# One line of modulation sums through two layers, not emptied at the borders of stages

## The diff under test

The sums leave `beside` and become one task in a new line, `steady`, which takes a step at each beat as the others do but which neither `settle` nor `drain` waits for. `mod_stages` lists their spacing: up to the last sum that has a context vector, one in two beats (as before); up to the last of layer 2, two in three beats (before: one in each beat, in layer 0's feed forward); those of layer 3, one in three beats (as before). The drains behind layer 0's mixer and behind layer 1's feed forward go, and an assertion says that the line is empty when layer 2 begins.

```diff
     def __init__(self):
-        self.order, self.after, self.beside = [], [], []
+        self.order, self.after, self.beside, self.steady = [], [], [], []
 
     def beat(self):
-        for line in (self.after, self.beside):
+        for line in (self.after, self.beside, self.steady):
             for task in list(line):
...
+def mod_stages():
+
+
+    first = list(range(EARLY_MODS, MODS_OF[0][-1] + 1))
+    second = list(range(MODS_OF[0][-1] + 1, LAST_CTX_MOD + 1))
+    third = list(range(LAST_CTX_MOD + 1, MODS_OF[2][-1] + 1))
+    yield from one_each([("mod", m) for m in first + second], 1)
+    yield [("row_load",)]
+    yield from ([], [], [], [("row",)])
+    for n in range(0, len(third), 2):
+        yield [("mod", third[n])]
+        yield [("mod", m) for m in third[n + 1:n + 2]]
+        yield []
+    yield from one_each([("mod", m) for m in MODS_OF[3]], 2)
+
+
 def stage_order():
     w = Weave()
     w.order.append(("start",))
     w.order += [("mod", m) for m in range(EARLY_MODS)]
-    later = list(range(EARLY_MODS, MODS_OF[0][-1] - KT + 1))
-    w.beside.append(one_each([("mod", m) for m in later], 1))
+    w.steady.append(mod_stages())
     first_mixer(w, 0)
-    w.drain()
-    rest = list(range(MODS_OF[0][-1] - KT + 1, MODS_OF[2][-1] + 1))
-    n = rest.index(LAST_CTX_MOD) + 1
-    w.beside.append(in_turn(*(
-        one_each([("mod", m) for m in rest[:n]], 1), [[("row_load",)], [], [], [("row",)]],
-        one_each([("mod", m) for m in rest[n:]], 0))))
     feed_forward(w, 0)
-    w.beside.append(one_each([("mod", m) for m in MODS_OF[3]], 2))
     first_mixer(w, 1)
     w.beside.append(iter([[("tables",)]]))
     w.order.append(("rel", 2))
     feed_forward(w, 1)
-    w.drain()
     for layer in (2, 3):
+        assert not w.steady
         second_mixer(w, layer)
```

## What the kernel has to compute

```python
def adaln(cvec, w, b, n):
    m = jax.nn.silu(cvec) @ w[:, : n * D_MODEL] + b[: n * D_MODEL]
    return jnp.split(m, n, axis=-1)
...
        cmod = adaln(c_ctx, w_mod[l], b_mod[l], 2 if last else 6)
        hc = modulate(rms_norm(x_ctx, norm1_g[l]), cmod[0], cmod[1])
...
        sh1, sc1, g1, sh2, sc2, g2 = [m[:, None, :] for m in adaln(c, w_mod[l], b_mod[l], 6)]
        hl = modulate(rms_norm(x_lat, norm1_g[l]), sh1, sc1)
...
        x_lat = x_lat + g1 * mixer_merge(pa, o, pc, P, lam_init)
        h2 = modulate(rms_norm(x_lat, norm2_g[l]), sh2, sc2)
        x_lat = x_lat + g2 * conv_ffn(h2, P)
```

## Where the time went without the edit

| | |
|---|---|
| time, median of 3 runs | 2465.84 us (2463.75 to 2466.05) |
| the profiled execution | 2459.3 us, span 2458.0 us |
| granted TensorE clock, mean | 0.901 |
| TensorE matmuls busy | 2021.2 us, 82% of the span |
| VectorE busy | 1621.8 us, 66% |
| ScalarE busy | 910.1 us, 37% |
| GpSimd busy | 272.0 us, 11% |
| chain that ended last, by engine | PE 48%, DVE 31%, DMA 9%, ACT 7%, issue 4% |
| of it, the sums (line 1314) and their loads | 8% and 8% |

### Profiler output for the unedited kernel

The page is one execution under the profiler, slowest core; times in us unless marked ns, Lnnn a source line. Parts: engine busy times, 40 slices in busy tenths (PEclk is TensorE's granted clock), DMA queues, the critical chain, the costliest instruction groups (busy, mean ns, idle before and its releaser), DMA issues.

```text
span 2458.0 us, 30002 instructions
## 1 busy us (share of the span) xinstructions
PE 2021.2 (82%) x12004; PEld 1715.0 (70%) x12004; DVE 1621.8 (66%) x2760; ACT 910.1 (37%) x1517; POOL 272.0 (11%) x335
## 2 busy tenths in 40 slices
PE   5867658998788777840799999889899899898998
PEld 4645426676566566630699888677899887677998
DVE  3999666887677678764866647555645656647455
ACT  1422441432123133330355444443444444443443
POOL 0010000122122101001022011000121010000220
PEclk8988768999999888875799999899899899999999
DMA  7322101345766523335245634224455443233554
GB/s 299 112 94 86 69 18 69 136 160 191 259 234 228 189 96 134 117 104 195 99 174 183 203 108 154 78 82 148 155 187 185 152 143 109 79 119 127 183 173 135
DMA packets 70203, 354.24 MB, mean 144 GB/s; under 512 B 7472, under 2 KB 11952, under 8 KB 47536
## 3 DMA queue, kind: packets, MB, share of 16 engines
q1 hardware_dynamic: 43424, 255.32, 29.6%
q0 software_dynamic: 26640, 97.01, 11.3%
HBM read 351.24 MB, written 1.05 MB: 143 GB/s over the span
## 4 chain that ended last, share of the span: by engine, by line
PE 48%; DVE 31%; DMA 9%; ACT 7%; issue 4%; SPq 1%; DVEq 0%; POOL 0%; ACTq 0%
PE psum L758 13%; PE psum L760 13%; PE psum L759 13%; DVE sb_mod_scratch L1314 8%; DMA sb_modring<-w_modT 8%; DVE r_ring L1290 3%; ACT sb_hi L976 3%; PE psum L801 3%; PE psum L785 3%; DVE sb_tmp L1408 2%; DVE sb_tmp L1440 2%; DVE sb_tmp L1354 1%; ACT sb_tmp L1229 1%; PE psum L817 1%; DVE sb_cols L1692 1%
## 5 line engine op out<-in xcount | busy, mean ns | idle before, releaser
L758 PE MATMUL psum<-r_h_hi,sb_hi 128*128 128x256 f32 (+1 forms) x2608 | 846.3, 325 | 78.9 <-DVE r_h_lo L1346 43.3
L1290 DVE TENSOR_TENSOR r_ring<-sb_ring,sb_hi 128x1024 fp32r<-128x1024 f32 (+3 forms) x490 | 550.9, 1126 | 482.6 <-ACT sb_hi L976 481.9
L760 PE MATMUL psum<-r_h_hi,r_ring 128*128 128x256 f32 (+1 forms) x2608 | 815.0, 312 | 0.0
L759 PE MATMUL psum<-r_h_lo,sb_hi 128*128 128x256 f32 (+1 forms) x2480 | 769.7, 310 | 0.0
L976 ACT ACTIVATE sb_hi<-sb_ring 128x1024 fp32r<-128x1024 f32 (+3 forms) x490 | 477.2, 976 | 579.8 <-PE psum L760 507.9
L758 PEld LDWEIGHTS psum<-r_h_hi,sb_hi 128*128 128x128 f32 x2608 | 508.9, 195 | 164.3 <-issue 69.7
L760 PEld LDWEIGHTS psum<-r_h_hi,r_ring 128*128 128x128 f32 x2608 | 509.0, 195 | 27.2
L759 PEld LDWEIGHTS psum<-r_h_lo,sb_hi 128*128 128x128 f32 x2480 | 483.7, 195 | 25.3 <-issue 3.8
L1314 DVE SCALAR_TENSOR_TENSOR sb_mod_scratch<-sb_modring,sb_crow 128x1024 f32<-128x1024 f32 x224 | 291.9, 1303 | 122.4 <-DMA sb_modring<-w_modT 113.0
L758 PE MATMUL psum<-r_arena,sb_hi 128*128 128x256 f32 (+1 forms) x704 | 223.1, 317 | 34.3 <-DVE r_ring L1290 18.7
L759 PE MATMUL psum<-r_arena,sb_hi 128*128 128x256 f32 (+1 forms) x704 | 221.0, 314 | 0.0
(11 more groups left out here) (230 smaller groups left out, 2195.7 us busy)
## 6 DMA issues: line engine op xcount, KB each, us to landing
sb_ring<-w_stream SPq DMA_DIRECT2D x176, 1024.0 KB, 4.8
sb_modring<-w_modT POOLq DMA_DIRECT2D x176, 512.0 KB, 3.6
sb_ring<-w_stream SPq DMA_DIRECT2D x64, 704.0 KB, 4.0
sb_arena<-w_mod SPq DMA_DIRECT2D x8, 512.0 KB, 12.8
sb_ring<-w_stream SPq DMA_DIRECT2D x4, 912.0 KB, 4.5
sb_ring<-w_stream SPq DMA_DIRECT2D x4, 768.0 KB, 4.2
sb_ring<-w_stream SPq DMA_DIRECT2D x4, 640.0 KB, 3.9
sb_mix<-w_modT POOLq DMA_DIRECT2D x4, 512.0 KB, 12.1
```

The lines of the kernel that those rows point to most:

```text
L758: mm(m.now[:, 0:n], hi[:, k, :], z_hi, start=begin, stop=False)
L759: mm(m.now[:, 0:n], hi[:, k, :], z_lo, start=False, stop=False)
L760: i = mm(m.now[:, 0:n], lo[:, k, :], z_hi, start=False, stop=end)
L1290: tt(rounded, plain, m.high(grp).bitcast(F32), ALU.subtract).then_inc(*lows.inc("lo", t))
```

## On the chip

Run time went down by 4.4%.

The kernel after takes 2355.62 us (median of 4 runs, 2352.48 to 2356.85), against 2464.8 us before in the same session: a ratio of 0.9556, with an interval of 0.9539 to 0.9572. That is 109 us less. Its profiled execution has a span of 2353.5 us and a mean granted clock of 0.916.

The account below looks back on a forecast made before the run. TensorE was taken to bound the four layers except where a border holds it: 2465.8 - 76 - 4 - 35 - 5 + 20 + 2, about 2368 us; predicted 2370 us, range 2344 to 2398 us.

Parts of the forecast that it names:

- The tail in layer 1's mixer: Layer 1's first mixer: 30 waiting sums of layer 3, emptied in one go with TensorE at rest, go; 76 us gained.
- 4 for the clock: Layer 1's first mixer: perhaps 4 us more gained, as the clock shows 0.50 in the stretch where the sums were emptied.
- The cost in the feed forward: Layer 1's feed forward: half of layer 3's waiting sums move there, where VectorE has idle time; 2 us lost.
- Layer 0's feed forward: Layer 0's feed forward, before with one sum per half product: 40 us gained, 35 from waits and 5 from the clock.
- TensorE's wait for low parts: Layer 0's feed forward: TensorE waits 21.3 + 16.4 us for low parts VectorE makes behind the sums' loads; 35 us gained.
- GpSimd's parts of the hidden values: Layer 0's feed forward: TensorE's wait for these parts was put at nothing, so no gain was counted.
- matmuls slowed by the clock: Layer 0's feed forward: matmuls that the clock slows get faster; 5 us gained.
- The spacing: Layer 0's feed forward: three half products, at least 24 matmuls of 0.41 us, last 10 us, twice what two sums need.
- The 16 double sums: End of layer 0's mixer: about 15 sums for both vectors, 38 us of VectorE, move in, some on the chain; 20 us lost.
- Loads, not sums: Layer 0's feed forward: VectorE waited 64.2 us for loads of the sums, and TensorE for low parts behind them.

## Looking back

### Why the prediction was right, and which terms were too small

The prediction was 2370 us and the range 2344 to 2398; 2355.6 us lies inside, 14 us below the likeliest case. The main cause of the outcome is that TensorE waits far less for sums that wait for their loads. In two places GpSimd's two buffers could not supply VectorE, and VectorE, which works in order, kept TensorE from its operands: 76 us at rest in layer 1's mixer, which went, and 57.2 us of waiting for VectorE's and GpSimd's low parts in layer 0's feed forward, of which 10.5 stayed. With the unemptied line for layer 3's sums alone the kernel took 2409.5 us, 54 us less than before; with the old spacing of one sum a beat (a beat follows each half product) put back in layer 0's feed forward, the kernel after took 2403.5 us, 48 us more.

*The tail in layer 1's mixer* was put at 76 us and 4 for the clock, against 2 us in layer 1's feed forward. The mixer fell by 74.4 us, from 311.6 to 237.2. The mechanism was right: TensorE had nothing to do from 1090 to 1166 us, and the sums had nothing to do with what TensorE waited for. Of the 4 us for the clock 2.4 came (TensorE was busy 173.9 us in this stretch before, 171.5 after). The cost in the feed forward was sized too small: 8.5 us, and with 22 sums in it instead of 16, 14.1 us. It is 0.5 to 0.6 us for a sum, not nothing, though VectorE is busy for only 159 of the 212 us there.

*Layer 0's feed forward* is where the forecast was off: 40 us were counted, 63.3 measured (467.9 to 404.6 us). Of TensorE's wait for low parts 35 us were counted, and 31.1 came. The terms that failed are the two others: GpSimd's parts of the hidden values were put at nothing, and 15.6 us came; matmuls slowed by the clock were put at 5, and TensorE's busy time fell by 16.2. The sizing went by one window, from 614 us on, and by one wait. The window left out the border at 573 to 582 us. The row read for the sizing even named 7.3 us of waiting for GpSimd, and they were not counted; over the whole stretch this wait was 15.6 us and went to nothing. The granted clock of the stretch was 0.94 of 2.4 GHz before and 0.97 after; at the first border, from 576 to 596 us of the kernel before, it was 0.74.

GpSimd issues the loads of the sums and also makes the low parts of the hidden values, in order; a load that waits for its buffer holds the hidden values up behind it. The timelines of before (start us, us, engine, line, operation [idle before, releaser]), of ScalarE, GpSimd and TensorE:

```profile
576.62 0.63 ACT L1169 ACTIVATE r_arena<-sb_tmp 128x512 fp32r<-128x512 f32 x1 [0.75 <-DVE sb_tmp L1569]
```

```profile
579.50 0.54 POOL L1744 DMA_DIRECT2D sb_modring<-w_modT  x1 [4.87 <-DVE sb_mod_scratch L1314]
580.05 1.59 POOL L1769 TENSOR_TENSOR r_arena<-sb_tmp,r_arena 128x512 fp32r<-128x512 f32 x1
```

```profile
572.74 0.39 PE L759 MATMUL psum<-r_arena,sb_hi 128*128 128x512 f32 x1
572.98 0.40 PE L760 MATMUL psum<-r_arena,r_ring 128*128 128x512 f32 x1
581.70 0.79 PE L758 MATMUL psum<-r_arena,sb_hi 128*128 128x512 f32 x1 [8.33 <-POOL r_arena L1769]
```

ScalarE was done with the part at 577.25 us, and GpSimd came to it at 580.05, behind a load that had waited 4.87 us for a sum: 2.8 of TensorE's 8.33 us. The rest lies ahead of that: VectorE took a double sum from 569.89 to 573.76 us before it came to this hidden value.

The spacing was argued with a slip. Three half products of the down product, at the least 24 matmuls of 0.41 us, were said to last 10 us, twice what two sums need. But 0.4 us is the length of one matmul, and matmuls overlap: in the lines above they start 0.24 us apart. By these starts an estimate for 24 is 5.8 us, little more than the 5.1 us that two sums with their loads took in layer 1's tail, and beside the weights the loads took longer (4.9 us at the median). So in the down product the new spacing is not wide enough: VectorE still waits there (26.5 us for loads from 586 to 660 us), and the 10.5 us of waiting that are left to TensorE are all in it. In the gate and value products, whose half products have 12 matmuls each, the wait for low parts went from 22.9 us to nothing.

*The 16 double sums* were booked as a cost only, 20 us at the end of layer 0's mixer. That cost was about right: 22.5 us between the two traces, 15.6 against a run in which these sums were held back and the order in the mixer was that of before. But they also left the feed forward, where they made VectorE and GpSimd late at the first border, and they pulled the whole line 14 sums ahead, so that it was past layer 2's sums when the feed forward ended. With them held back, the kernel took 2376.7 us, 21 us slower than with them moved: 25 us lost in the feed forward and 11 in layer 1 for 15.6 won in the mixer. That the third condition row, loaded at the same border, was behind this was tried and is not so: with it moved away, the kernel still took 2376.7 us. How the 25 us divide among the double sums at the border and the later end of the line is shown by the waits alone (8.3 us for GpSimd at the border, 9.9 at the end), and no run took them apart. Nor are double sums needed for a wait at that border: with one single sum in each half product it was 6.9 us.

*Loads, not sums.* That the loads and not VectorE's 1.3 us for a sum make one sum a beat too dense was argued from a wait of 64 us, and the runs bear it out: with one sum a beat and the loads of layer 2's sums cut to an eighth, layer 0's feed forward took 415.1 us instead of 449.6, while the sums stayed as long. What makes the 10.5 us that still part it from 404.6 stays open.

That the sum came within 14 us is in part luck: in the traces, 23 us counted too little in layer 0's feed forward stand against 17 counted too favourably elsewhere (5.6 in layer 1's mixer, 6.5 in its feed forward, 2.5 in layer 0's mixer, 2.2 in layers 2 and 3). The gains of the runs cannot be added up, since the stretches share the line: a sum that is early in one is missing in the next.

### What to carry to other kernels

Background work that is to be spread needs its own clock: a line that no border empties, and a spacing wide enough that each load has landed before its consumer reaches it, sized by the starts of the matmuls and not by their lengths, and for the shortest products that the line runs beside. Count a moved piece twice, as a cost where it lands and as relief where it leaves, and look in every queue it passes through, the one that issues its loads as well. Size a wait over the whole stretch with all its borders, not over the slice in which it is easiest to see.

### What the runs showed of the hardware

A load of 512 KB issued by GpSimd took 3.5 us (median, 1095 to 1160 us of the kernel before) where no weights moved, and 4.9 us (median) beside the stream of weights, 600 to 700 us of the kernel after; one of 64 KB beside that stream still took 2.3 us. The Trainium skill, page "DMA: Bandwidth & Descriptors", section "Anatomy of one DMA — SWDGE (gpsimd) path", gives a fixed 2.0 us and 436 GB/s, by which an estimate is 3.2 us for the large load and 2.15 for the small one. The 3.5 and 2.3 us agree within a tenth; the 4.9 us lie half above, and the measured times are the ones used here.

A sum beside GpSimd's subtraction was about twice as long. The timeline of the kernel before (start us, us, engine, line, operation), of GpSimd and of VectorE:

```profile
570.09 1.30 POOL L1769 TENSOR_TENSOR r_arena<-sb_tmp,r_arena 128x512 fp32r<-128x512 f32 x1
```

```profile
569.89 2.60 DVE L1314 SCALAR_TENSOR_TENSOR sb_mod_scratch<-sb_modring,sb_crow 128x1024 f32<-128x1024 f32 x1
...
572.53 1.23 DVE L1314 SCALAR_TENSOR_TENSOR sb_mod_scratch<-sb_modring,sb_crow 128x1024 f32<-128x1024 f32 x1
```

The first sum overlaps GpSimd's 1.30 us in full and takes 2.60 us; the next of the same shape, 2.6 us later, with GpSimd at rest, takes 1.23. The Trainium skill, page "Advanced Engine Details and Errata", section "GPSIMD Details", says that GpSimd shares a read and a write interface with VectorE, and that VectorE's instructions with two inputs in SBUF conflict with it. The trace agrees: this sum reads two such inputs, and grew by about the time that GpSimd was busy.
